# Two mixers in one fused block: projections gathered at the front as three products of rounded parts, finer streams, and a step order for each engine

## The chip, the cores and the metric

The kernel runs on one core of one Trainium2 chip. The metric is the device time of one execution in microseconds, the median of the runs shown. Smaller is better.

## What is computed

A transformer-like block over 1024 positions of width 1024, all in fp32, followed by a second block. The part that matters here is the first block's two mixers, which both read a projection `p` of the normalised and modulated input `h`:

```
h = rmsnorm(x, norm_g) * (1 + scale) + shift
p = h @ w_in                                     # 1024 x 1024 by 1024 x 4224
y_rwkv = rwkv7_group(p[..., :RWKV_COLS], ...)    # 8 heads of 64, r k v, decay, iclr, gate
y_sb   = stick_breaking_group(p[..., RWKV_COLS:], sb_norm_g)   # 8 heads of 64, q k v, gate
x = x + gate * (concatenate([y_rwkv, y_sb]) @ w_out)
...
def step(state, inp):                            # RWKV-7, over 1024 positions
    sa = einsum('bhij,bhj->bhi', state, -kk_t)
    state = state * w_t + sa * b_t + v_t * k_t
    y_t = einsum('bhij,bhj->bhi', state, r_t)
...
log_1m = where(mask, log_sigmoid(-z), 0)         # stick breaking, z = q k / 8, strictly causal
after  = cumsum(log_1m, reverse=True) - log_1m
attn   = where(mask, exp(log_sigmoid(z) + after), 0);  o = attn @ v
```

Behind it come the output projection, a gated linear attention over latent and context positions, its output projection, and a convolutional feed-forward layer. None of these is touched apart from the names of some semaphores.

## The kernel before

The program is a row of stages, each with one function per engine: prologue (modulation vector, normalisation, transposition of `x` into `hT`), mixers, output projection, the second block's mixer, and its feed-forward layer. The change concerns the prologue's end and the mixers stage.

The input `hT` is 8 tiles of 128 channels by 1024 positions. A column tile of `w_in` (`ct`, 33 of them: r, k, v and gate of the RWKV mixer, its one low-rank tile, and q, k, v and gate of stick breaking) is 128 x 1024. Its product with `hT` is a step `proj` (or `gate`) for each half `t` of 512 positions, cut in two halves of 4 products (`part`, then the rest), with fp32 operands. The results go from PSUM through ScalarE (ACT) into the tiles that use them; a projected r, k or v lands in the one tile `raw` and is mixed with its shifted self on VectorE (DVE).

Both mixers go through their 8 heads as 4 pairs `ht`. For RWKV a pair's *preparation* (`prep_steps`: low-rank products, normalisation, decay scans) is followed by its *chain* (`chain_steps`): in each half `hf` of 512 positions, a triangular inverse of 128 x 128 tiles by doubling (`inv`, `lvl`, `lvl2`, `lvl3`: products on PE, a copy `ub` on ACT, masked copies into `tb` and `ttb` on DVE), then four chunks in which the state moves on (`c1`, `c2`, `c3`, with the DVE copies `xs`, `sa` and `state` between the products). Stick breaking (`stick_steps`) goes through 12 items (query block, key half) for each pair, both heads in one step: scores (`s1`, tiles `tile_sk`, `tile_sq`, into two PSUM banks of their own), exponentials and logarithms on ACT, three DVE steps `sw` with a scan, transposes (`s2`, of `z`), and the product with the values (`s3`, from `attn_t` and `tile_svt`). A fourth stream, `modulation_steps`, multiplies the modulation weights `w_ada`.

The order comes from `scheduled`: it takes the four streams, and a table of costs for each step's parts (`model1`), and lays the steps out in one row, `order1`, the stream with the most work left first among the steps that could start by the time the PE is free. Every engine then runs through this one row: PE, ACT, DVE and the SyncE queue (SP), which loads the weights, each do their parts of the steps in the row's order. All PSUM results but the scores and the stick-breaking sum share five banks in rotation. Weights pass through a ring of four buffers (`W`). Finished pairs are written to DRAM (`mix_kept`) by GpSimd (POOL).

The line of nearly every PE row is that of the helper `mm`, L341.

Of the kernel before, what the change touches and what calls it, by code (L numbers as in the profile page):

```python
# [9 lines left out]
F32 = mybir.dt.float32  # L10
# [157 lines left out]
def scheduled(streams, model, banks, ring, urgent, weights=lambda step: (None, 0, False), slots=1, load=0.0):  # L168
# [10 lines left out]
    free = dict.fromkeys(("PE", "ACT", "DVE", "POOL"), 0.0)  # L179
# [69 lines left out]

def numbered(order, banks, n=0):  # L250

    nth, first, seen = {}, {}, {}
    for step in order:
        assert step not in nth, step
        nth[step] = seen.get(step[0], 0)
        seen[step[0]] = nth[step] + 1
        first[step] = n
        n += banks.get(step[0], 0)
    return nth, first, n


def build(nc, x, cols, fconst, iconst, lora_w, ctx, w_ada, w_in, w_out, w_ada2, w_hg, w_hgo, w_up, w_down, out):
    with ExitStack() as stack:
# [41 lines left out]

        mix_dram = nc.dram_tensor("mix_kept", [KT, P, SEQ], F32).ap()
        x_dram = nc.dram_tensor("x_kept", [TT, P, D], F32).ap()
        mix_kept = [sem(f"mix_kept{k}") for k in range(KT)]
# [40 lines left out]
        def mod_source(b, k, half):  # L349
# [6 lines left out]
        hT = sb("hT1", [P, KT, SEQ], st=s1)  # L356
        lora = sb("lora", [P, 4 * P], st=s1)
        raw = sb("raw", [P, SEQ + 1], st=s1)
        TILES = ("zt", "v", "mneg", "tmp", "r0", "r1", "k0", "k1", "a0", "a1", "kk0", "kk1", "vt0", "vt1",
                 "bo0", "bo1", "ktok", "btok", "yt", "sq", "sk", "sv", "svt")  # L360
        T = {n: sb(f"tile_{n}", [P, SEQ], st=s1) for n in TILES}
        zbuf = [[sb(f"z{h}{i}", [P, BANK], st=s1) for i in range(2)] for h in range(2)]
        attn_t = [sb(f"attn_t{h}", [P, BANK], st=s1) for h in range(2)]
        lt, mt, rb, rk, tb, ttb, ub = ([sb(f"{n}{h}", [P, BANK], st=s1) for h in range(2)]
                                       for n in ("lt", "mt", "rb", "rk", "tb", "ttb", "ub"))
# [3 lines left out]
        in_chunk = sb("in_chunk", [P, SEQ], BF16, st=s1)  # L369
# [9 lines left out]
        rstd_set, xs_set, turned, h_dve, h_act = (sem(n) for n in ("rstd_set", "xs_set", "turned", "h_dve", "h_act"))  # L379
        ic_set = sem("ic_set")  # L380
        ada_tiles = [T[n] for n in ("zt", "v", "mneg", "tmp", "ktok", "btok", "yt", "sq", "sk", "sv", "svt")] + [raw[:, 1:SEQ + 1]]
# [35 lines left out]

        def prologue_pool(g):
# [4 lines left out]
            for b in (*lt, *mt, *rb, *rk):  # L423
                g.e.memset(b, 0.0).then_inc(cells_set, 1)
# [4 lines left out]
        def prologue_scalar(a):  # L429
# [6 lines left out]
            for g in range(NB):  # L436
# [9 lines left out]
                a.e.activation(cells_of, cells_of, ACT.Exp, scale=-0.5).then_inc(rstd_set, 1)  # L446
                a.wait_ge(rstd_set, g + 1)
# [3 lines left out]
            for u in range(1, NB * KT, 2):  # L451
                g, k = divmod(u, KT)
                a.wait_ge(turned, u + 1)
                a.e.activation(hT[:, k, bank_cols(g)], bank[1 + u % 7], ACT.Identity, scale=gain1[:, k:k + 1],
                               bias=mod1[:, k:k + 1]).then_inc(h_act, 1)

# [26 lines left out]
        def prologue_vector(v):  # L483
# [15 lines left out]
            v.wait_ge(mod1_out, 3)  # L499
            for u in range(0, NB * KT, 2):  # L500
                g, k = divmod(u, KT)
                v.wait_ge(turned, u + 1)
                v.e.tensor_scalar(hT[:, k, bank_cols(g)], bank[1 + u % 7], gain1[:, k:k + 1], mod1[:, k:k + 1],
                                  ALU.mult, ALU.add).then_inc(h_dve, 1)
            v.mark(v.e.memset(raw[:, 0:1], 0.0))
# [11 lines left out]

        def prep_steps():
            for t in range(NB):
                yield from halves("proj", IN_Z, t)  # L520
            yield ("tanh",)
            for ht in range(4):
                if ht >= 2:
                    yield ("need", ("chain", ht - 2))
                for ct in (IN_R, IN_K, IN_V):
                    for t in range(NB):
                        yield from halves("proj", ct + ht, t)
# [6 lines left out]
                yield ("kmix", ht)  # L534
                yield ("rsum", ht)
# [6 lines left out]
        def chain_steps():  # L542
            for ht in range(4):
                yield ("need", ("prep", ht))
                for g in range(NB):
                    yield ("ktok", ht, g)
                for g in range(NB):
                    yield ("btok", ht, g)
                for hf in range(2):
                    yield ("inv", ht, hf, 0)  # L550
# [10 lines left out]
                    for h in range(2):  # L561
                        yield ("lvl3", ht, hf, h)
                    for i in range(4):
                        for kind in ("c1", "c2", "c3"):
                            yield (kind, ht, hf, i)
                yield ("done", ("chain", ht))
                yield ("ysum", ht)
# [2042 lines left out]
```

## Time and profile before

| | |
|---|---|
| median of 3 runs | 3423.33 us (3422.33 to 3428.26) |
| the profiled execution | 3428.4 us, its span 3426.6 us |
| prologue, to the first projection | 47.6 us |
| mixers stage, first projection to last result | 47.6 to 1317 us |
| output projection | 1334 to 1455 us |
| second block's mixer and its output projection | 1476 to 2670 us |
| feed-forward layer | 2685 to 3427 us |
| PE busy, DVE busy, ACT busy over the span | 86%, 50%, 31% |

Busy shares are averages over stages with different limits. A row of a window table gives the stretch, its length, then each engine's busy time in it with the number of instructions, the mean TensorE clock that was granted (1 is 2.4 GHz) and the DMA share. An fp32 product leaves two PE records, a product of rounded parts one.

### The profile page before, as it was taken

The numbers are of one execution on the slowest core, as the hardware profiler recorded it, in microseconds if no ns is written. First come the engines' busy times: TensorE is split into PE (matmuls) and PEld (weight loads), VectorE is DVE, ScalarE is ACT, GpSimd is POOL, SyncE is SP. The second block draws the span as 40 slices with busy tenths as digits, with TensorE's granted clock in tenths as the row PEclk, the third lists the DMA queues.
The fourth block names the chain that finished last, engine by engine and source line by source line (L and its number), as shares of the span: only waits on it lengthen the run. The fifth ranks groups of instructions, "written<-read, shape, count | busy, mean of one in ns | idle before, by whom it ended". The sixth has DMA issues, their size and how long they took to land.

```text
span 3426.6 us, 36883 instructions
## 1 busy us (share of the span) xinstructions
PE 2941.2 (86%) x15412; PEld 2123.9 (62%) x15412; DVE 1710.4 (50%) x2651; ACT 1066.8 (31%) x1704; POOL 54.3 (2%) x107
## 2 busy tenths in 40 slices
PE   6988899899889887938879789787796899999995
PEld 3345646754665663436757668666544788888884
DVE  1254724841673562243643634526313576676675
ACT  3223323331442341243433424425213212222212
POOL 0000000000000000000000000000000000000000
PEclk9989999899899997968989889899798899999997
DMA  5224210001001003010001010010111111111101
GB/s 199 84 101 141 75 37 25 1 25 37 1 1 37 7 1 153 38 48 25 20 25 37 19 37 26 13 49 20 69 54 37 43 37 56 56 37 56 56 31 49
DMA packets 43797, 159.86 MB, mean 47 GB/s; under 512 B 4848, under 2 KB 5232, under 8 KB 43632
## 3 DMA queue, kind: packets, MB, share of 16 engines
q1 hardware_dynamic: 40464, 145.97, 12.2%
q0 software_dynamic: 3168, 11.54, 0.8%
q8 instruction: 122, 2.00, 0.2%
q14 instruction: 43, 0.35, 0.0%
HBM read 141.76 MB, written 15.73 MB: 46 GB/s over the span
## 4 chain that ended last, share of the span: by engine, by line
PE 77%; DVE 11%; ACT 6%; issue 3%; DMA 2%; SPq 1%; POOLq 0%; DVEq 0%; POOL 0%; ACTq 0%
PE bank L341 75%; PE bank L903 1%; DVE z L1119 1%; DMA w<-w_ada 1%; DVE states_hi L2038 1%; DVE w_r L1938 1%; PE bank L1749 1%; DVE X L1908 1%; DVE z L1126 0%; DMA raw<-w_ada 0%; DVE ot L1931 0%; DMA ow<-w_out 0%; ACT L334 0%; DMA ht<-mix_kept 0%; ACT z L1298 0%
## 5 line engine op out<-in xcount | busy, mean ns | idle before, releaser
L341 PE MATMUL bank<-hT,w 128*128 128x512 f32 x1056 | 467.0, 598 | 5.5 <-DMA w<-w_in 3.8
L341 PE MATMUL bank<-X_r,wp 128*128 128x512 f32 x1408 | 435.2, 390 | 0.0
L341 PEld LDWEIGHTS bank<-hT,w 128*128 128x128 f32 x1056 | 198.9, 192 | 247.9 <-issue 238.9
L341 PEld LDWEIGHTS bank<-X_r,wp 128*128 128x128 f32 x1408 | 265.6, 189 | 55.5
L341 PE MATMUL bank<-h_low,wh 128*128 128x512 f32 x640 | 262.7, 410 | 23.9 <-DVE w_r L1938 23.9
L341 PE MATMUL bank<-hT_low,wp 128*128 128x512 f32 x704 | 275.6, 391 | 6.9 <-DVE hT_low L2414 6.9
L341 PE MATMUL bank<-h_high_r,w_r 128*128 128x512 f32 x640 | 255.1, 399 | 0.0
L341 PE MATMUL bank<-h_high_r,wh 128*128 128x512 f32 x640 | 254.5, 398 | 0.0
L341 PE MATMUL bank<-wd,fa 128*128 128x512 f32 x1056 | 244.8, 393 | 10.2 <-issue 9.0
L341 PEld LDWEIGHTS bank<-wd,fa 128*128 128x128 f32 x1056 | 200.1, 190 | 53.2 <-issue 9.4
L1410 DVE TENSOR_TENSOR prod<-bank,rows 128x512 f32<-128x512 f32 x208 | 142.5, 685 | 180.0 <-PE bank L341 180.0
L341 PEld LDWEIGHTS bank<-h_low,wh 128*128 128x128 f32 x640 | 124.0, 194 | 53.8 <-DVE w_r L1938 28.3
L341 PEld LDWEIGHTS bank<-hT_low,wp 128*128 128x128 f32 x704 | 132.8, 189 | 35.0 <-DVE hT_low L2414 7.3
L341 PEld LDWEIGHTS bank<-h_high_r,wh 128*128 128x128 f32 x640 | 123.6, 193 | 27.6
L341 PEld LDWEIGHTS bank<-h_high_r,w_r 128*128 128x128 f32 x640 | 124.3, 194 | 24.4 <-issue 0.7
L1412 DVE TENSOR_TENSOR h_high<-h_high,prod 128x512 f32<-128x512 f32 x192 | 132.9, 692 | 6.7
L2494 ACT ACTIVATE fraw<-bank 128x512 f32<-128x512 f32 x88 | 52.2, 594 | 226.5 <-PE bank L341 226.5
L1271 ACT ACTIVATE ub<-bank 128x512 f32<-128x512 f32 x96 | 56.7, 596 | 166.7 <-PE bank L341 166.7
L341 PE MATMUL bank<-tb,lt 128*128 128x128 f32 x768 | 104.7, 288 | 2.1 <-DVE tb L1045 1.1
L341 PE MATMUL bank<-ttb,ub 128*128 128x128 f32 x768 | 101.6, 276 | 3.6 <-ACT ub L1271 3.6
L1055 DVE COPY_PREDICATED tb<-ic,bank 128x512 f32<-128x512 int8 x80 | 58.4, 731 | 92.0 <-PE bank L341 91.9
L341 PEld LDWEIGHTS bank<-tb,lt 128*128 128x128 f32 x768 | 95.6, 199 | 12.4 <-issue 5.7
(435 smaller groups left out, 4842.0 us busy)
## 6 DMA issues: line engine op xcount, KB each, us to landing
w<-w_ada SPq DMA_DIRECT2D x60, 512.0 KB, 4.6
w<-w_up SPq DMA_DIRECT2D x44, 512.0 KB, 3.8
w<-w_hg SPq DMA_DIRECT2D x40, 512.0 KB, 3.7
w<-w_in SPq DMA_DIRECT2D x33, 512.0 KB, 4.0
w<-w_down SPq DMA_DIRECT2D x22, 512.0 KB, 3.7
mixT<-mix_kept SPq DMA_DIRECT2D x8, 512.0 KB, 7.3
X<-x SPq DMA_DIRECT2D x8, 512.0 KB, 13.0
x_kept<-X POOLq DMA_DIRECT2D x8, 512.0 KB, 2.9
```

The source lines that it names most:

```text
L341: return t.e.matmul(o, lhsT, rhs, start=start, stop=stop, skip_group_check=True)
L903: i = t.e.transpose(R.ap(n + h)[:, tile_cols(j)], zbuf[h][b % 2][:, tile_cols(j)], C["ident"])
L1055: v.e.copy_predicated(quad(tb[h]), rep(M[f"low{m}"]), quad(R.ap(n))).then_inc(R.empty(n), 1)
L1119: written[h] = v.mark(v.e.tensor_tensor_scan(back, one.broadcast_to([P, width]), back, first, ALU.mult, ALU.add))
L1271: a.e.activation(ub[h], R.ap(n), ACT.Copy).then_inc(R.empty(n), 1)
L1410: v.e.tensor_tensor(prod[g], Q.ap(n), gate_row[:, bank_cols(g)], ALU.mult).then_inc(Q.empty(n), 1)
L1412: v.e.tensor_tensor(X[:, t, bank_cols(g)], X[:, t, bank_cols(g)], prod[g], ALU.add).then_inc(x_sum, 1)
L1749: i = t.e.transpose(Q.ap(n)[:, tile_cols(j)], src[:, tile_cols(c)], C["ident"])
L1908: i = v.e.tensor_tensor_scan(b[:, at:at + CTX][:, ::way], chunk_start, lf[:, at:at + CTX][:, ::way], 0.0, ALU.mult, ALU.add)
L1938: v.e.tensor_tensor(split_low(key), W.ap(key), split_high(key).bitcast(F32), ALU.subtract).then_inc(w2_low, 1)
L2038: i = v.e.scalar_tensor_tensor(out=to, in0=at[:, c, :], scalar=dec[part][:, GROUP * g + c:GROUP * g + c + 1], in1=Q.ap(n + odd)[:, tile_co ...
L2494: a.e.activation(fraw[:, 1 + g * BANK:1 + (g + 1) * BANK], Q.ap(n), ACT.Copy).then_inc(Q.empty(n), 1)
```

## The change

- The prologue no longer writes `hT`. It makes `h1_high`, the value rounded to the reduced format fp32r, and `h1_low`, the rest, one ACT copy and one DVE subtraction for each of 16 pieces of 128 x 512 more than before. A step `ws` does the same to each weight tile (ACT copy into `w1_part`, DVE subtraction back into the ring's buffer).
- Each of the 528 fp32 products becomes three products of parts (weight high by rest, weight rest by high, high by high).
- All 33 column tiles are projected first. Those of pair 0 of RWKV are used at once; the other 29 are written to DRAM (`ahead_kept`) by POOL, gates already through their sigmoid, and read back by SP (`back`) when needed. Every other stream but the first pair's preparation and the modulation waits for the end of all projections (`all_ahead`).
- The streams become eleven: the inverse and the chain of states are two streams with two sets of `mt`, `rb`, `rk`, `ttb`; the end of a pair (`y_steps`) is one of its own with two tiles `yt`; stick breaking is one stream for each head (`head_steps`), and two more for loading and finishing.
- `timed` takes the place of `scheduled` in this stage. It lets the parts of a step start by engine, the earliest first, and gives back a row of steps for each engine. PE, DVE and ACT follow their own rows, SP and POOL rows sorted by the planned times.
- The 14 zeroed tiles of the inverse are zeroed by POOL after the last projection (8 of them in the prologue before), since they share memory with `h1_high` and `h1_low`.

The diff, cut to its core:

```diff
+def timed(streams, model, banks, ring, weights, slots, load):
...
+        heads = [(max(t, free[parts[i][0]]), most, n, None) for n, (k, step, parts, i, t, most) in enumerate(flight)]
+        for k, l in enumerate(lists):
+            if at[k] < len(l) and l[at[k]][0] != "need":
+                t = begin(k)
+                if t < math.inf:
+                    heads.append((max(t, free[model(l[at[k]])[1][0][0]]), -left[k][at[k]], len(flight), k))
...
+        t, most, n, k = min(heads, key=lambda h: h[0:3])
...
+        k, step, parts, i, _, most = flight[n]
+        engine, us, *table_of = parts[i]
+        if table_of and table_of[0] != table:
+            us, table = us + 1.3, table_of[0]
+        free[engine] = t + us
+        order[engine].append(step)
...
+                a.wait_ge(h_dve, u // 2 + 1)
+                a.wait_ge(h_act, u // 2 + 1)
+                for at in (u - 1, u):
+                    a.e.activation(h1_high[:, at % KT, bank_cols(g)], h1_whole(at), ACT.Copy).then_inc(h_high, 1)
...
+            def rest_of_h(u):
+                for at in (u, u + 1):
+                    g, k = divmod(at, KT)
+                    v.wait_ge(h_high, at + 1)
+                    v.e.tensor_tensor(h1_low[:, k, bank_cols(g)], h1_whole(at), h1_high[:, k, bank_cols(g)].bitcast(F32),
+                                      ALU.subtract).then_inc(h_low, 1)
...
+        def all_ahead():
+            for ct in AHEAD:
+                yield ("need", ("used", ct))
...
+        def inverse_steps():
+            yield from all_ahead()
             for ht in range(4):
                 yield ("need", ("prep", ht))
...
+        def head_steps(h):
+
+            for ht in range(4):
+                yield ("need", ("queries", ht))
+                yield ("s1", ht, *STICK[0], h)
...
             if kind in ("s1", "sw", "s2", "s3"):
                 width = item_shape(*step[2:4])[1] / BANK
...
-                    "s1": lambda: (["stick", "z", item], [("PE", 0.1 + 0.86 * width), ("ACT", 0.9 + 2.7 * width)]),
...
-                    "s3": lambda: ([item], [("PE", 0.1 + 0.9 * width)]),
...
+                    "s1": lambda: ([("z", h), item, ("see", ("from", SB_K + step[1]))],
+                                   [("PE", 0.1 + 0.43 * width), ("ACT", 0.45 + 1.35 * width)]),
...
+                    "s3": lambda: ([("turned", h), ("see", "values")], [("PE", 0.1 + 0.45 * width)]),
...
-        order1 = scheduled([chain_steps(), prep_steps(), stick_steps(), modulation_steps()], model1, BANKS1, 5,
-                           lambda left, since: -left, weights1, 4, 4.0)
-        nth1, first1, r_uses = numbered(order1, BANKS1)
+        by1, at1 = timed([inverse_steps(), chain_steps(), y_steps(), split_steps(), prep_steps(), ahead_steps(), query_steps(),
+                          stick_steps(), head_steps(0), head_steps(1), modulation_steps()], model1, BANKS1, 5, weights1, 4, 4.0)
...
-            for step in order1:
+            for step in by1["PE"]:
...
-                        i = mm(t, R.ap(n), W.ap(("in", ct))[:, tile_cols(k)], hT[:, k, bank_cols(g)], k == 0, k == KT - 1)
+                        high, low = h1_high[:, k, bank_cols(g)], h1_low[:, k, bank_cols(g)]
+                        mm(t, R.ap(n), w[:, tile_cols(k)], low, k == 0, False)
+                        mm(t, R.ap(n), rest[:, tile_cols(k)], high, False, False)
+                        i = mm(t, R.ap(n), w[:, tile_cols(k)], high, False, k == KT - 1)
...
+                    if ht == 0 and hf == 0:
+                        g.wait_ge(*last_ahead)
+                        for i, kept in enumerate(ahead_kept):
+                            g.wait_ge(kept, 16 * len(KEPT[i::2]))
+                        for b in (*lt, *mt[0], *rb[0], *rk[0], *mt[1], *rb[1], *rk[1]):
+                            g.e.memset(b, 0.0).then_inc(cells_set, 1)
```

What this does to the engines' rows. First PE where a pair's inverse ends and its chain of states begins, before (`tb`, `ttb`, `ub`: the inverse; `state`, `xs`, `sa`: the chain; `z`, `tile_sk`: stick breaking, with `bank1` head 0 and `bank2` head 1):

```order
L341 MATMUL bank4<-ttb0,ub0 128x128 x4
L341 MATMUL bank5<-ttb1,ub1 128x128 x4
L341 MATMUL bank6<-state0,tile_kk1 128x128
L341 MATMUL bank6<-tile_vt1,mt0 128x64
L341 MATMUL bank6<-tile_vt1,mt1 128x64
L341 MATMUL bank7<-xs,ttb0 128x64
L341 MATMUL bank7<-xs,ttb1 128x64
L341 MATMUL bank1<-tile_sk,tile_sq 128x512
L341 MATMUL bank2<-tile_sk,tile_sq 128x512
L903 MATMUL bank3<-fc,z00 128x128 x3
L903 MATMUL bank4<-fc,z10 128x128 x3
L341 MATMUL bank5<-tile_vt1,tile_ktok 128x128
```

PE at the like place after the change (`ttb0`, `ttb1` now carry the set's number ahead of the head's; `w1,cz1` is modulation):

```order
L430 MATMUL bank2<-tile_sk,tile_sq 128x512
L430 MATMUL bank6<-tb1,lt1 128x128 x4
L430 MATMUL bank7<-ub0,ttb10 128x128 x4
L430 MATMUL bank3<-ttb10,ub0 128x128 x4
L1023 MATMUL bank4<-fc,tile_k1 128x128 x4
L1171 MATMUL bank5<-fc,z00 128x128 x3
L1171 MATMUL bank6<-fc,z10 128x128 x3
L430 MATMUL bank7<-ub1,ttb11 128x128 x4
```

```order
L430 MATMUL bank3<-xs,ttb00 128x64
L430 MATMUL bank3<-xs,ttb01 128x64
L430 MATMUL bank4<-tb0,lt0 128x128 x4
L1171 MATMUL bank5<-fc,z01 128x128 x4
L430 MATMUL bank0<-attn_t0,tile_svt 64x128 x4
L430 MATMUL bank6<-tile_vt1,tile_ktok 128x128
L430 MATMUL bank6<-sa,tile_btok 128x128
L430 MATMUL bank7<-tile_r1,state0 128x128
```

The products of the next half's inverse now stand between those of the chain of states, and the two heads' scores and value products no longer stand side by side: a `bank1` and a `bank2` row of the scores are neighbours in 18 of 48 items (48 of 48 before), and `attn_t0` and `attn_t1` rows, which alternated within every item, now follow each other a head at a time.

DVE at the start of a pair's chain of states, before (`z` rows come in twos, one for each head; `ic` rows are masked copies of the inverse):

```order
L1129 COPY_PREDICATED z00<-ic,small 128x128
L1129 COPY_PREDICATED z10<-ic,small 128x128
L1064 MEMSET state0 128x128
L1066 COPY xs<-bank6 128x128
L978 SCALAR_TENSOR_TENSOR tile_kk0<-tile_k0,colt,tile_kk0 128x1024
L983 TENSOR_SCALAR tile_tmp<-tile_a0,colt,small 128x1024
L1069 COPY sa<-bank7 128x128
```

DVE at the like place after the change:

```order
L1336 MEMSET state0 128x128
L1329 COPY_PREDICATED tb0<-ic,bank7 128x512
L1332 COPY_PREDICATED ttb10<-ic,bank3 128x512
L1339 COPY xs<-bank4 128x128
L1278 SCALAR_TENSOR_TENSOR tile_v<-in_chunk,tile_mneg 128x1024
L1281 TENSOR_TENSOR small<-tile_v 128x8
L1283 TENSOR_TENSOR small<-small,tile_v 128x7
L1284 TENSOR_TENSOR tile_tmp<-tile_v 128x1024
L1342 COPY sa<-bank3 128x128
L1329 COPY_PREDICATED tb1<-ic,bank6 128x512
L1332 COPY_PREDICATED ttb11<-ic,bank7 128x512
```

The masked copies of the inverse (`tb`, `ttb`) now stand among the copies of the chain of states, as do the wide operations of a later pair's preparation, which stood there before too.

Last, PE at the end of the projections after the change (`h1_high` and `h1_low`: projections; `cz` and `modrow`: modulation; `tile_kk0,tile_a0`: the first scores of pair 0's inverse):

```order
L430 MATMUL bank7<-h1_low,w1_0 128x512
L430 MATMUL bank7<-h1_high,w0_r 128x512
L430 MATMUL bank7<-h1_high,w1_0 128x512
L430 MATMUL bank3<-w1,cz0 32x512 x2
L430 MATMUL bank4<-w2,cz0 32x512 x2
L430 MATMUL bank5<-w3,cz0 32x512 x2
L430 MATMUL bank6<-w0,cz0 32x512 x2
L1201 MATMUL bank7<-fc,modrow 128x64 x4
L430 MATMUL bank3<-w1,cz1 32x512 x2
L430 MATMUL bank3<-w2,cz1 32x512 x2
L430 MATMUL bank4<-tile_kk0,tile_a0 128x128
```

All 1584 projection rows, three in place of one fp32 row, now stand ahead of the first row of an inverse, a chain or a score; before, they were spread over the stage. Among them stand only the PE rows of pair 0's preparation (four low-rank products, four sums, eight transposes) and two modulation steps.

## Rows read from the trace of the kernel before

**Rows 1.** Window table, the mixers stage: stretch, length, busy by engine, clock, DMA.

```profile
47.00:1317.00 1270.00, 1143.20 (x6176) 721.69 (x6176) 623.17 (x1092) 415.93 (x778) 21.10 (x36) 0.93 0.12 40
```

**Rows 2.** Window table of the projections' instructions alone (tile hT): whole stage, one stretch.

```profile
47.00:1317.00 1270.00, 466.99 (x1056) 198.90 (x1056) 0.54 (x1) 0.53 (x1) 0.93 0.12 40
420.00:560.00 140.00, 111.72 (x256) 48.09 (x256) 0.00 (x0) 0.00 (x0) 0.99 0.11 38
```

**Rows 3.** Window table, four stretches without a projection, then the stage's last full one.

```profile
360.00:420.00 60.00, 51.74 (x410) 42.78 (x410) 46.30 (x74) 19.52 (x38) 0.00 (x0) 0.94 0.10 36
...
560.00:690.00 130.00, 114.85 (x911) 98.42 (x911) 96.95 (x172) 52.10 (x105) 2.40 (x4) 0.90 0.00 1
...
850.00:985.00 135.00, 119.74 (x935) 101.06 (x934) 96.89 (x181) 56.08 (x114) 2.55 (x4) 0.90 0.00 1
1130.00:1210.00 80.00, 68.29 (x544) 57.94 (x543) 53.27 (x115) 31.03 (x76) 2.34 (x4) 0.89 0.00 1
1210.00:1290.00 80.00, 65.78 (x405) 44.47 (x404) 50.36 (x95) 36.24 (x66) 0.00 (x0) 0.91 0.02 7
```

**Rows 4.** Waits of PE in the stage: total us, times, longest.

```profile
PE bank L341 <- DVE xs L1066: 18.6, 23, 2.7
PE bank L341 <- DVE z L1126: 12.4, 5, 4.0
...
PE bank L341 <- DVE state L1064: 9.0, 4, 2.8
PE bank L341 <- DVE sa L1069: 6.8, 11, 1.3
PE bank L341 <- DVE state L1078: 6.3, 6, 1.5
```

**Rows 5.** Chain of waits, two unbroken PE pieces: start, length (fp32 output projection; feed-forward layer).

```profile
1345.09 109.58 PE bank L341 x248
...
2684.75 678.53 PE bank L341 x2984
```

**Rows 6.** Timeline, PE: start, length, names, records.

```profile
130.13 1.12 PE L341 MATMUL bank<-tile_zt,lora 64*128 64x512 f32 x2
...
643.52 1.06 PE L341 MATMUL bank<-ub,ttb 128*128 128x128 f32 x8
644.41 1.06 PE L341 MATMUL bank<-ttb,ub 128*128 128x128 f32 x8
645.40 1.16 PE L341 MATMUL bank<-tile_kk,tile_k 64*128 64x128 f32 x16
646.49 2.05 PE L341 MATMUL bank<-tb,lt 128*128 128x128 f32 x16
...
1272.79 1.13 PE L341 MATMUL bank<-tile_sk,tile_sq 64*128 64x512 f32 x4
...
1278.31 1.09 PE L341 MATMUL bank<-attn_t,tile_svt 128*64 128x128 f32 x16
```

**Rows 7.** Timeline: the stage's start; then the second block's split of its input.

```profile
41.70 5.83 ACT L454 ACTIVATE hT<-bank,small 128x512 f32<-128x512 f32 x8 [13.72 <-DVE small L497]
...
47.63 18.69 PE L341 MATMUL bank<-hT,w 128*128 128x512 f32 x43 [0.92 <-DVE hT L503]
...
1483.38 0.63 ACT L2097 ACTIVATE h_high_r<-ot 128x512 fp32r<-128x512 f32 x1 [1.48 <-DVE ot L1931]
1484.05 0.69 DVE L1933 TENSOR_TENSOR h_low<-ot,h_high_r 128x512 fp32r<-128x512 f32 x1 [0.69 <-ACT h_high_r L2097]
```

**Rows 8.** Tile w_r, the second block's split weights: the DVE subtraction, and PE's waits for it.

```profile
L1938 DVE TENSOR_TENSOR w_r<-w,wh x40: 1203/1224/1226, 1519.3 to 2455.5; 128x1024 fp32r<-128x1024 f32 x40
...
  PE bank L341: 52.1, 17
```

**Rows 9.** Timeline, POOL: two zeroed tiles; DMA issues: a finished pair written.

```profile
1.40 0.98 POOL L424 MEMSET lt<- 128x512 f32 x2
...
mix_kept<-tile_yt POOLq DMA_DIRECT2D x4, 512.0 KB, 2.9
```

More of the change, by code:

```diff
@@ L178, in scheduled @@
     order, done, held = [], set(), {}
-    free = dict.fromkeys(("PE", "ACT", "DVE", "POOL"), 0.0)
+    free = dict.fromkeys(("PE", "ACT", "DVE", "POOL", "SP"), 0.0)
     ready, seen, out, table = {}, {}, [], None
@@ L615, in model1 @@
             kind = step[0]
[L616 to L625 removed]
+            if kind == "ws":
+                return [("w", step[1])], [("ACT", 1.1), ("DVE", 1.2)]
@@ new lines, in model1 @@
+            if kind == "back":
+                ct = step[1]
+                lane = ("raw", SHIFTED.index(ct) % 2) if ct in SHIFTED else "values" if SB_V <= ct < SB_G else ("from", ct)
+                return [lane], [("SP", 4.0)]
+            if kind == "shift":
+                return ["prep", ("raw", SHIFTED.index(step[1]) % 2)], [("DVE", 2.3)]
+            if kind in ("part", "proj", "keep"):
+                ct, g = step[-2:]
+                if kind == "part":
+                    return [("see", ("w", ct))], [("PE", 2.75)]
+                parts = [("PE", 2.75), ("ACT", 0.6)]
+                if kind == "keep":
+                    return [], parts + ([("DVE", 0.7)] if ct in range(IN_G, SB_Q) or ct >= SB_G else [])
+                return [("raw", SHIFTED.index(ct) % 2)], parts
@@ L637, in model1 @@
             heads = [("head", 0), ("head", 1)]
+            slot = ("slot", (2 * step[1] + step[2]) % 2) if kind in ("inv", "lvl3", "c1", "c2", "c3") else None
             return {
@@ L686, in build @@
         obank, zbank = bank[0], bank[1:3]
-        SHIFTED = [IN_Z] + [ct + ht for ht in range(4) for ct in (IN_R, IN_K, IN_V)]
         for s in order1:
-            if s[0] == "part" and s[3] == 0:
-                W.plan(("in", s[2]), w_in[s[2]])
-                W.used(("in", s[2]), R.full(first1[s[1], s[2], 1]))
+            if s[0] == "ws":
+                ct = s[1]
+                W.plan(("in", ct), w_in[ct])
+                W.used(("in", ct), R.full(first1["keep" if ct in KEPT else "proj", ct, 1]))
             if s[0] == "mod":
@@ L1114, in mixers_vector @@
                     elif part == 1:
-                        for h, w in enumerate(bufs):
-                            v.wait_ge(v.own, written[h])
-                            back = w[:, 0:width][:, ::-1]
-                            first = 0.0 if kc == qb // 4 else later_sum[h]
-                            written[h] = v.mark(v.e.tensor_tensor_scan(back, one.broadcast_to([P, width]), back, first, ALU.mult, ALU.add))
+                        v.wait_ge(v.own, written[h])
+                        back = w[:, 0:width][:, ::-1]
@@ L1198, in mixers_scalar @@
[L1198 to L1206 removed]
+                    at = SHIFTED.index(ct)
```

760 lines of the change are left out of this document (478 added, 282 removed).

## The prediction

> **What bounds the kernel now.** I read the share of busy time by engine first, then windows of the mixers stage, then what PE waits for in it, then single rows. The stage lasts 1270 us of the 3426.6 us span, with PE busy 1143.2 us, DVE 623.2 and ACT 415.9 [rows 1]. PE is the bound, and 126.8 us of the stage are its idle time. The projections hold 467.0 us of PE [rows 2], so the rest of the work holds 1143.2 - 467.0 = 676.2. The reader should see that projections are what fills PE: between 420 and 560 us they are 111.7 of 140 us [rows 2], while in the four stretches without any PE is busy for 51.74 + 114.85 + 119.74 + 68.29 = 354.6 of 405 us, 87.6%, at a granted clock of 0.89 to 0.94 [rows 3] (a mean of the two levels, 1 for 2.4 GHz and 0.5 for 1.2). In those stretches DVE is busy for 293.4 us, 72.4%, so the two engines hand work to each other and neither is full. Of PE's idle time, the copies `xs`, `sa` and `state` of the chain of states hold 18.6 + 9.0 + 6.8 + 6.3 = 40.7 us, and one DVE step of stick breaking 12.4 [rows 4].
>
> The change takes the filler away from the long part of the stage, puts it in front, and must then run everything else without it. So I cost a front (projections) and a rest.
>
> **The front.** Today the first projection starts at 47.6 us, 5.9 us after the first piece of `hT` [rows 7]. Now each of the 16 pieces needs also a rounding on ACT and a subtraction on DVE. The second block does the same at 0.63 and 0.69 us [rows 7]. DVE then has 5.8 + 16 x 0.69 = 16.9 us of work, ACT 5.8 + 16 x 0.63 = 15.9, side by side. Behind it comes the first weight tile's split, 1.2 us on DVE [rows 8] and about as much on ACT before it. That is 41.7 + 16.9 + 2.4 = 61 us; I take 62, a loss of 14 us, and nothing covers it but two modulation steps.
>
> One product of rounded parts costs 678.53 / 2984 = 0.2274 us where such products run unbroken, an fp32 one 2 x 109.58 / 248 = 0.884 [rows 5]. 528 x 0.884 = 467, what the stage shows [rows 2]. Now it is 1584 x 0.2274 = 360 us, 107 less. The Trainium skill (TensorE: Matmul & The Clock Gate, section Back-to-back issue gap) gives about 131 ns for a 512-column product in a sustained stream, by which the front would be 153 us shorter and the time 3171 us. The trace does not agree (227 ns for this very kind), so I give that reading under one chance in a hundred.
>
> Among the projections PE also has pair 0's eight 512-wide rows, at 1.12 us alone [rows 6] 9 us, and the transposes and two modulation steps, some 3 us. The 33 weight splits (40 us of DVE, as much of ACT) lie beside 360 us in which these engines have little else, and two buffers of rounded weights give each 10.9 us. The 29 results written out, 512 KB each, land 2.9 us after their issue [rows 9] and have two buffers too. I cost both at nothing; without that cover it is the fifth case below. The front ends at 62 + 360 + 12 = 434 us.
>
> **The seam.** The inverse's zeroed tiles wait for the last result to land, 2.9 us, then for 14 memsets of 0.49 us on POOL, 6.9 [rows 9]: 10 us. In that time PE has the modulation rows that the order shows there. Between 0 and 10 us are lost; I take 6. The rest starts at 440 us.
>
> **The rest.** PE's 676.2 us lose the 12 that went to the front and gain what the split heads cost. A lone 64-row product of 512 columns takes 1.12 us and the pair of both heads 1.13 [rows 6], so the second head has been free. Of 48 items 18 keep their heads as neighbours; 30 pay one more product each, 384 columns wide on average (per pair of heads six items of 512, two each of 384, 256 and 128): 30 x 0.884 x 0.75 = 20 us. The value products show the same: 16 records take 1.09 us, where 8 of full width take 1.06 [rows 6]. A head by itself pays for 0.75 x 0.89 us more per item: 48 x 0.67 = 32, less 19 places where one head's last product lies beside the other's first (4 us), so 28. Last, a change between product shapes costs: 644.41 to 645.40 is 0.99 us where 643.52 to 644.41 is 0.89, and the way back from 645.40 to 646.49 is 1.09 for 0.89 us of columns, together 0.3 [rows 6]. The order has 78 runs of score rows where there were 48, and 77 runs of value rows for 48: 59 x 0.3 = 18 us. Sum: 676 - 12 + 20 + 28 + 18 = 730 us of PE.
>
> DVE's demand is at most its 623 us of today, since the splits lie in the front; over the length found below that is 80%, above the 72.4% that it reaches now, so PE alone does not decide.
>
> How much longer than 730 us the rest takes depends on the share that PE stays busy. At today's 87.6% it is 833 us; with no idle time, 730. What speaks for more: the 53.1 us of waits named above, 42% of all idle, belong to places where the order now puts other streams' rows (the inverse among the chain of states, one head's products while the other's scan runs). With the waits of one head for its twin added, I take half of the idle share as gone: 93.8%, 730 / 0.938 = 778 us. The stage ends at 440 + 778 = 1218 instead of 1317 us: 99 us less. Nothing behind it changes in work or order. The profiled execution took 3428.4 us, so 3329 for its like; it stands 5 us above the median, so **3324 us**.
>
> **The rivals.** *The own orders buy nothing:* PE stays at 87.6%, 833 us, the stage ends at 1273, 44 us less: 3379. For it speaks that PE and DVE both carry more of the rest than now, and the five shared banks still rotate in one order.
>
> *They pay in full:* PE at 97% with the clock near 0.95, which shortens 730 to 730 x 0.90 / 0.95 = 692; 713 us, 164 less: 3259. For it speak eleven streams instead of four; against it, DVE would be at 87%, which no stretch in [rows 3] shows (77% at best).
>
> *Slower, by rows that are planned too tight:* the new table costs a lone score product of 512 columns at 0.53 us and a lone value product at 0.55, half of the 0.884 and 0.89 that the rows give. The plan is then about 66 us short on PE, and as each engine's row is fixed, DVE and ACT stand at steps whose input is late while others are ready, and PE in turn at full banks. It decides when PE's share falls under 730 / 877 = 83%. The stage's last stretch, 1210 to 1290, is at 82% today [rows 3]. At 78%: 936 us, 59 more: 3482. Against it: today's row, with one order for all, is more rigid.
>
> *No change, by the clock:* the rest has no long run of wide products any more. Today's stretches of that kind are granted about 0.90, those with projections 0.99 [rows 2, 3]. If it fell to 0.80, 730 would become 821, and at 93.8% 876 us: 1 us less, 3422. The Trainium skill (same page, section Loop structure matters more than you think) says that the loop nest settles whether products stay at the full clock, and that scattered ones run cold; that speaks against gathering the dense products in one place. The rows bear out a drop to 0.90, not to 0.80.
>
> *The front starves:* in the second block PE waited 52.1 us on 40 such weight splits [rows 8]. At that rate 33 cost 43 us: 3367. There DVE was busy with other steps; here it is not.
>
> **How the numbers follow.** Chances: forecast 0.50, own orders buy nothing 0.17, pay in full 0.14, slower 0.10, clock 0.05, starved front 0.04. Faster by more than 0.2% (7 us, about what a measurement of this kernel can tell from no change) holds the first three and the last, 0.85; within it the clock's case, 0.05; slower 0.10. The range leaves out the slower case, half of the clock's and the best third of "in full": 3245 to 3420 us.
>
> **What would show it.** In the profile after: three-product rows unbroken from about 62 to 434 us at 0.227 us each and a clock near 1; PE idle under 10 us at the seam; from there to the stage's end about 778 us with PE busy 93 to 94%, DVE about 75 to 80%, a clock of 0.90 or more; waits for `xs`, `sa` and `state` well under 40 us; score and value products together some 48 us more of PE. Wrong would make it: a rest longer than 877 us, a clock near 0.8 in it, or gaps among the projections.

## The result

The change makes the kernel faster: 3380.49 us (3378.91 to 3382.18), where the kernel before took 3425.8 us on the same chip. The ratio is 0.9869 (95% interval 0.9851 to 0.9886): 45 us, 1.3%. The prediction was 3324 us (102 less), in a range of 3245 to 3420. The sign and the range held; the gain is less than half of the forecast. The time lies almost on one of the rivals (own orders buy nothing, 3379), but the experiments show that this rival's reason is not what happened.

### The profile page after: what moved, and what is told of

Its sections match the earlier page's. It is cut to its first block, busy times and chain, and to the rows that moved or that the text cites. A ratio compares the mean times of both kernels' runs of the same rounds, so it can differ in the third digit from the quotient of the medians.

```text
span 3379.6 us, 38170 instructions
## 1 busy us (share of the span) xinstructions
PE 2909.2 (86%) x15940; PEld 2264.4 (67%) x15940; DVE 1769.5 (52%) x2701; ACT 1109.8 (33%) x1737; POOL 75.6 (2%) x142
## 4 chain that ended last, share of the span: by engine, by line
PE 77%; DVE 12%; ACT 5%; issue 2%; DMA 1%; SPq 0%; POOL 0%; POOLq 0%; DVEq 0%; ACTq 0%
PE bank L430 75%; PE bank L1171 1%; DVE z L1389 1%; PE bank L2036 1%; DVE w_r L2225 1%; DVE states_hi L2325 1%; DVE X L2195 1%; DMA ow<-w_out 0%; ACT L423 0%; DVE ot L2218 0%; DMA w<-w_ada 0%; DVE z L1380 0%; PE bank L1023 0%; DVE z L1395 0%; DMA ht<-mix_kept 0%
## 5 line engine op out<-in xcount | busy, mean ns | idle before, releaser
L430 PEld LDWEIGHTS bank<-X_r,wp 128*128 128x128 f32 x1408 | 265.5, 189 | 55.5
L430 PE MATMUL bank<-h_low,w 128*128 128x512 f32 x528 | 209.7, 397 | 2.1 <-DVE w_r L1217 2.1
L430 PE MATMUL bank<-h_high,w 128*128 128x512 f32 x528 | 209.2, 396 | 0.0
L430 PE MATMUL bank<-h_high,w_r 128*128 128x512 f32 x528 | 207.3, 393 | 0.0
L430 PE MATMUL bank<-tb,lt 128*128 128x128 f32 x768 | 113.6, 302 | 12.2 <-DVE xs L1339 6.1
L430 PEld LDWEIGHTS bank<-tb,lt 128*128 128x128 f32 x768 | 102.9, 212 | 27.9 <-issue 24.5
L1217 DVE TENSOR_TENSOR w_r<-w,w 128x1024 fp32r<-128x1024 f32 x33 | 40.3, 1222 | 154.1 <-ACT w L1466 154.1
L430 PEld LDWEIGHTS bank<-h_low,w 128*128 128x128 f32 x528 | 99.2, 188 | 31.2 <-DVE w_r L1217 5.5
```

The lines of the kernel that those rows point to most:

```text
L430: return t.e.matmul(o, lhsT, rhs, start=start, stop=stop, skip_group_check=True)
L1217: v.e.tensor_tensor(w_rest[W.at["in", ct] % RING], W.ap(("in", ct)), w1_part[at % 2].bitcast(F32), ALU.subtract).then_inc(w_low, 1)
```

## The profile after

The window table of the kernel after (columns as in [rows 1]): the front, the rest up to the last long PE row, the rest up to the next stage, and the rest with the seam, from the last projection's end to the stage's last result.

```profile
59.00:436.00 377.00, 374.43 (x1594) 297.56 (x1595) 68.86 (x70) 79.51 (x108) 15.01 (x28) 1.00 0.25 90
436.00:1256.00 820.00, 724.46 (x5094) 559.36 (x5093) 592.84 (x1043) 362.94 (x676) 32.77 (x53) 0.90 0.17 58
436.00:1273.00 837.00, 728.67 (x5104) 560.87 (x5102) 600.34 (x1049) 369.42 (x686) 33.83 (x55) 0.90 0.17 58
441.30:1268.30 827.00, 723.37 (x5081) 556.82 (x5080) 596.29 (x1045) 367.56 (x682) 33.30 (x54) 0.90 0.17 58
```

The front is full (374.4 of 377 us at clock 1.00). The rest holds about the PE work that was forecast (730), 723.4 us, but takes 827 us for it, a share of 87.5%. (Windows that begin at 436 us hold some 5 us of the front's end as well; to the last long row the share is 88.3%, to the next stage 87.1%.) The timeline has the front's first row, a piece of its end, and the stage's last result on DVE:

```profile
59.28 0.50 PE L430 MATMUL bank<-h_low,w 128*128 128x512 f32 x1 [1.64 <-DVE w_r L1217]
...
437.08 0.39 PE L430 MATMUL bank<-h_low,w 128*128 128x512 f32 x1
...
440.78 0.39 PE L430 MATMUL bank<-h_high,w_r 128*128 128x512 f32 x1
441.01 0.40 PE L430 MATMUL bank<-h_high,w 128*128 128x512 f32 x1
441.34 2.77 PE L430 MATMUL bank<-w,cz 128*32 128x512 f32 x12
445.44 1.05 PE L430 MATMUL bank<-w,cz 128*32 128x512 f32 x4 [1.34 <-DMA w<-w_ada]
448.82 0.69 PE L1201 MATMUL bank<-fc,modrow 64*128 64x64 f32 x4 [2.32 <-DVE modrow L1427]
451.42 1.94 PE L430 MATMUL bank<-w,cz 128*32 128x512 f32 x8 [1.91 <-issue]
...
466.37 1.74 PE L430 MATMUL bank<-tile_sk,tile_sq 64*128 64x256 f32 x4 [5.88 <-DVE z L1395]
468.04 2.29 PE L430 MATMUL bank<-tb,lt 128*128 128x128 f32 x9
...
1266.39 1.90 DVE L1416 TENSOR_TENSOR tile_sg<-tile_sg,tile_sv 128x1024 f32<-128x1024 f32 x1
```

The stage ends at 1268.3 where it ended at 1317: 48.7 us less, and the span shrinks by 47 (3426.6 to 3379.6). So the gain lies in this stage, and with it the miss.

What PE waits for in the rest (total us, times, longest), to be read against [rows 4]:

```profile
PE bank L430 <- DVE z L1395: 24.4, 12, 5.9
PE bank L430 <- ACT attn_t L1589: 11.6, 13, 2.5
PE bank L430 <- DVE xs L1339: 9.7, 10, 6.1
PE bank L1171 <- ACT z L1582: 7.3, 5, 2.1
PE bank L430 <- DVE attn_t L1405: 6.4, 5, 3.6
PE bank L430 <- DVE tile_yt L1357: 6.3, 2, 4.1
PE bank L1171 <- DVE tb L1329: 5.1, 2, 4.6
PE bank L430 <- DVE state L1351: 4.7, 3, 1.6
...
PE bank L430 <- DVE sa L1342: 1.7, 3, 1.1
```

The waits of the chain of states (`xs`, `state`, `sa`) went down as planned. The four of stick breaking are now 24.4 + 11.6 + 7.3 + 6.4 = 49.7 us: for a score bank (`z` L1395), for the turned products, which are the transposes as ACT copies them out (`attn_t` L1589), for the attention out of ACT (`z` L1582), and for the turned products that DVE copies out (`attn_t` L1405). Before they were 12.4 + 11.7 + 5.9 + 0.9 = 30.9, as the groups of PE of the kernel before show (busy, mean ns of one, then the idle time before them and its releasers):

```profile
L341 PE MATMUL bank<-tile_sk,tile_sq 64*128 64x512 f32 (+3 forms) x192 | 55.5, 662 | 12.4 <-DVE z L1126 12.4
L903 PE MATMUL bank<-fc,z 128*128 128x128 f32 x288 | 53.6, 336 | 6.8 <-ACT z L1312 5.9 <-ACT raw L1199 0.8
L341 PE MATMUL bank<-attn_t,tile_svt 128*64 128x128 f32 x576 | 45.2, 296 | 16.0 <-ACT attn_t L1319 11.7 <-issue 3.0 <-DVE attn_t L1136 0.9
```

The same three groups after:

```profile
L430 PE MATMUL bank<-tile_sk,tile_sq 64*128 64x512 f32 (+3 forms) x192 | 86.1, 602 | 24.4 <-DVE z L1395 24.4
L430 PE MATMUL bank<-attn_t,tile_svt 128*64 128x128 f32 x576 | 81.5, 297 | 14.6 <-ACT attn_t L1589 11.6 <-DVE attn_t L1405 2.8
L1171 PE MATMUL bank<-fc,z 128*128 128x128 f32 x288 | 55.2, 315 | 15.3 <-ACT z L1582 7.3 <-DVE tb L1329 5.1 <-ACT ub L1542 1.1
```

Score and value products take 86.1 + 81.5 where they took 55.5 + 45.2: 67 us more, now that most heads stand without their partner.

## Experiments

Each kernel starts from the changed one unless the text says otherwise. Differences to the changed kernel are those of the ratios to the kernel before, times 3426 us; the intervals of the ratios reach some 5 to 8 us to either side.

**Loss of cover: the old kernel with a quarter of its projections (e8).** Why did PE's share not rise?

```diff
-                    for k in range(0, 4) if kind == "part" else range(4, KT):
+                    for k in (0,) if kind == "part" else (KT - 1,):
                         i = mm(t, R.ap(n), W.ap(("in", ct))[:, tile_cols(k)], hT[:, k, bank_cols(g)], k == 0, k == KT - 1)
```

> The kernel before the change with six of the eight products of each projection left out (of 1056 rows 264 stay), orders and all else as they are, so that the output is not the reference's. 350 us of PE's 1143 us of work in the stage go. Theory 'no cover lost' (the share of the stretches that hold no projections, 87.6%, is what the rest of the work has by itself): the stage takes 793 us of work at 88 to 90%, 880 to 905 us in place of 1270, time 3425 - 365 to 3425 - 390, about 3045. Theory 'the projections were the cover' (their products stood where the other streams wait): the share falls to 80 to 84%, the stage takes 945 to 990 us, time 3100 to 3145.

Measured: 3135.91 us, ratio 0.9152 (0.9137 to 0.9167). The stage as one window:

```profile
47.00:1023.00 976.00, 815.96 (x5384) 572.16 (x5384) 620.40 (x1092) 413.96 (x778) 20.50 (x35) 0.89 0.15 52
```

The projections that are left in it (tile `hT`):

```profile
47.00:1023.00 976.00, 134.30 (x264) 49.83 (x264) 0.29 (x1) 0.28 (x1) 0.89 0.15 52
```

PE's busy time fell by 1143.2 - 816.0 = 327 us, the stage by only 294. Idle time rose from 126.8 to 160, and the share fell to 83.6%. That is the second reading: the projections were cover. What the old streams reach with most of it gone is 83.6%, not the 87.6% of the four stretches in [rows 3]. It would be less with none: 134.3 of the 816.0 us are still projections.

**One order for all engines (e2).** Do own orders buy anything?

```diff
         order1 = list(at1)
+        by1 = {e: [s for s in order1 if e in [p[0] for p in model1(s)[1]]] for e in by1}
```

> Edit: TensorE, VectorE and ScalarE all run the steps in one order, that of the steps' planned beginnings, in place of an order each; nothing else changes. Theory 'own orders buy nothing': 3380 within 7 us. Theory 'own orders buy something, and what they bought was lost again because the projections are no longer there to fill PE': slower, PE's share of the rest 83% or less in place of 87%, rest 878 us in place of 836, time about 3420 or more.

Measured: 3482.43 us, ratio 1.0154 (1.0139 to 1.0169): 98 us slower than the changed kernel and slower than the kernel before. The window of the rest, and PE's longest waits in it:

```profile
436.00:1373.00 937.00, 782.58 (x5140) 596.41 (x5138) 602.35 (x1049) 373.44 (x687) 34.15 (x54) 0.86 0.15 52
```

```profile
PE bank L430 <- DVE z L1396: 75.5, 35, 6.4
PE bank L430 <- ACT attn_t L1590: 14.4, 11, 5.0
```

The share is 83.5%, the same as in e8. The wait for score banks is three times as long: in one row DVE comes to a score bank only behind every step that begins earlier on any engine. PE's row of steps is the same, step for step, in both kernels; what e2 changes are the rows of DVE and ACT. Their own orders are what brings the rest back to 87 or 88%.

**One order from the older planner (e5).** The common order of e2 was cut from a plan that reckons with own orders. This one uses `scheduled`, which reckons with a common one.

```diff
-        by1, at1 = timed([inverse_steps(), chain_steps(), y_steps(), split_steps(), prep_steps(), ahead_steps(), query_steps(),
...
+        order1 = scheduled([inverse_steps(), chain_steps(), y_steps(), split_steps(), prep_steps(), ahead_steps(), query_steps(),
...
+                           lambda left, since: -left, weights1, 4, 4.0)
+        by1 = {e: [s for s in order1 if e in [p[0] for p in model1(s)[1]]] for e in ("PE", "ACT", "DVE")}
+        at1 = {s: (float(i), float(i)) for i, s in enumerate(order1)}
```

> Edit: the same streams and prices as the changed kernel, but ordered by the older planner, which makes one order for all engines and reckons with it (the common order of e2 was cut from a plan that reckons with an order for each engine). If own orders carry the whole of what e2 lost (97 us), this one is near 3470. If e2 only lost by a plan that did not fit it, this one is near the changed kernel, 3380 to 3400, and own orders buy next to nothing. In between, 3420 to 3440, each has half.

Measured: 3609.36 us, ratio 1.0541 (1.0518 to 1.0563), far outside what either reading gave. Its projections end at 551 us. The front up to 436 us, and the rest from 551 to the stage's end:

```profile
59.00:436.00 377.00, 332.31 (x1378) 243.58 (x1379) 92.58 (x103) 77.98 (x101) 10.79 (x20) 0.94 0.32 110
551.00:1484.00 933.00, 771.29 (x4877) 578.28 (x4876) 568.48 (x988) 359.30 (x667) 34.32 (x54) 0.80 0.08 28
```

Its time is no clean price of a common order, since its front starves (332 of 377 us busy) and ends 110 us late. But its rest alone takes 933 us, at a share of 82.7%, about as long as the 937 us of e2, although it holds over 200 PE records fewer. So the doubt about e2 is smaller: this plan, made for one order, does not do better.

**Shorter items of stick breaking (e4).** Is the idle time that is left a matter of PE's order, or of how long an item takes from score to attention?

```diff
-                    a.mark(a.e.activation(w, zbank[h][:, 0:width], ACT.Abs))
-                    a.settle()
-                    a.mark(a.e.activation(w, w, ACT.Exp, scale=-1.0))
+                    a.mark(a.e.activation(w, zbank[h][:, 0:width], ACT.Exp, scale=-0.5))
...
-                        if on_diag:
-                            v.wait_ge(v.own, written[h])
-                            written[h] = v.mark(v.e.copy_predicated(w[:, diag], M["le"], zero.broadcast_to([P, P])))
```

> Left out, so that the output is not the reference's: ScalarE's absolute value (the exponential is taken from the score bank at once) and VectorE's first masking of the diagonal block. PE's work stays as it is; ScalarE loses 96 instructions of 0.48 us, VectorE 64 of 0.30 us, and an item of the stick breaking is 0.5 to 0.8 us shorter from score to attention. Theory 'PE's order and work': 3380 within 7 us. Theory 'the stick breaking's length': the waits of PE behind the stick breaking (score bank 24, turned products 18, attention 7 us) fall by a fifth to a half, 10 to 25 us faster.

Measured: 3354.01 us, ratio 0.9776 (0.9761 to 0.979): 32 us faster with PE's program untouched, more than the second reading gave. The same window, from 436 us to the last long PE row:

```profile
436.00:1225.00 789.00, 708.35 (x5084) 547.91 (x5083) 573.09 (x979) 313.43 (x578) 32.73 (x53) 0.92 0.17 60
```

Idle time fell from 95.5 to 80.7 us, and PE's own busy time by 16.1, at a granted clock of 0.92 for 0.90. PE's four waits behind stick breaking went from 49.7 to 22.3 + 7.4 + 7.1 + 4.4 = 41.2 us. So work of ACT and DVE does reach PE, and about half of what it gives shows as shorter PE work at the higher clock. How much of it is the shorter item, and how much the work that ACT and DVE no longer have, this run does not separate.

**The planner's prices (e1).** The planner books 556 us of PE work for the rest, and 653 of DVE (86% of its 760 us); the trace shows 729 and 600. The orders were laid for a stage that DVE bounds.

```diff
-                                   [("PE", 0.1 + 0.43 * width), ("ACT", 0.45 + 1.35 * width)]),
+                                   [("PE", 0.13 + 0.88 * width), ("ACT", 0.45 + 1.35 * width)]),
...
-                    "s3": lambda: ([("turned", h), ("see", "values")], [("PE", 0.1 + 0.45 * width)]),
+                    "s3": lambda: ([("turned", h), ("see", "values")], [("PE", 0.09 + 0.88 * width)]),
...
-                "c3": lambda: (["c", slot], [("PE", 1.3), ("DVE", 0.8), ("ACT", 0.3)]),
+                "c3": lambda: (["c", slot], [("PE", 2.07), ("DVE", 0.8), ("ACT", 0.3)]),
```

> Edit: only the planner's PE costs are changed, to what the trace of the changed kernel shows for each step (a score product 0.13 + 0.88 per full width where 0.1 + 0.43 stood, a value product 0.09 + 0.88 where 0.1 + 0.45 stood, a doubling level 1.04 and 1.95 where 0.9 and 1.8 stood, the chain's three steps 0.96, 0.59 and 2.07 where 0.5, 0.3 and 1.3 stood), and the two loads of the gates are booked on their tiles. The planner's PE sum for the rest of the stage rises from 556 to 717 us, beside 729 us in the trace. Theory 'wrong prices' (the orders were laid for a DVE-bound stage, so PE stands idle where the plan thought it had time): PE's share of the rest goes from 87% to about 94%, the rest falls by 55 us, time about 3325. Theory 'the streams themselves' (the share is set by how long each stream's steps take one after the other, whatever order is laid): no change, 3380 within 10 us.

Measured: 3362.03 us, ratio 0.9801 (0.9786 to 0.9815): 23 us faster than the changed kernel, between the two readings. The same window, from 436 us to the last long PE row:

```profile
436.00:1233.00 797.00, 702.98 (x5073) 544.87 (x5072) 587.96 (x1037) 369.75 (x681) 30.34 (x53) 0.92 0.16 57
```

The first reading's reason did not hold: idle time stays at 94 us and the share at 88.2%. What fell is busy time, by 21 us, with a clock of 0.92 and, in the plan, 26 score products beside their partner for 18. The planner, given true prices, itself lays the rest out in 839 us. So even this planner, by its own reckoning, did not find the 778 us of the prediction in these streams.

**Both heads in one stream (e3).**

```diff
-        def head_steps(h):
+        def head_steps():
...
+                for h in range(2):
+                    yield ("s1", ht, *STICK[0], h)
                 for n, item in enumerate(STICK):
                     for part in range(3):
+                        for h in range(2):
+                            yield ("sw", ht, *item, h, part)
```

> Edit: the two heads' streams of the stick breaking become one stream which takes both heads at each step, with the buffers and banks by head as they are; 32 of 48 score products then have their partner next to them in PE's order where 18 had. Theory 'PE-bound': each of the 14 pairs gained gives back 0.6 us of score and about as much of value product, some 18 us of PE work less, about 20 us of time, 3360. Theory 'the stick breaking's waits': the heads hold each other up, PE's waits for score banks and turned products grow by more than the pairs give back, 3400 or more.

Measured: 3389.96 us, ratio 0.9884 (0.9868 to 0.9901), within the uncertainty of the changed kernel. Up to the last long row:

```profile
436.00:1255.00 819.00, 690.31 (x5045) 538.15 (x5042) 591.68 (x1042) 384.53 (x696) 32.22 (x52) 0.90 0.16 57
```

PE's work falls by 34 us, more than was expected, and its idle time rises by 33. Neither reading holds alone. The pairs give back what they were priced at and more (score products 86.1 to 72.7 us, value products 81.5 to 71.1), and PE's waits for score banks and for turned products out of ACT grow (24.4 to 29.9 and 11.6 to 24.2 us).

**Partners side by side, heads apart (e7).** e1, and the planner prefers and prices a partner:

```diff
+                    near = 1.5 if order["PE"] and now[0] in ("s1", "s3") and order["PE"][-1][0:4] == now[0:4] else 0.0
+                    heads.append((max(t, free[model(now)[1][0][0]]) - near, -left[k][at[k]], len(flight), k))
...
+        if engine == "PE" and step[0] in ("s1", "s3") and order["PE"] and order["PE"][-1][0:4] == step[0:4]:
+            us *= 0.3
```

> Edit: e1's PE costs, and the planner knows that a score or value product right behind its partner costs 0.3 of its price, and takes the partner first where it could start within 1.5 us: 40 of 48 score pairs and 36 of 48 value pairs stand together (18 and 18 in the changed kernel), in two streams by head as before. The planner's rest is 821 us where e1's was 839. Theory 'work': PE's work of the rest falls by some 35 us as in e3, its share stays at e1's 88%, the rest falls from e1's 797 to about 760, 3325. Theory 'waits': as in e3 the share falls by as much as the work, 3360 within 8 us.

Measured: 3356.96 us, ratio 0.9802 (0.9783 to 0.982), the same as e1. To the last long row:

```profile
436.00:1229.00 793.00, 682.29 (x5065) 539.46 (x5064) 585.51 (x1041) 362.88 (x675) 32.28 (x53) 0.92 0.17 59
```

Work falls by 21 us against e1 and idle time rises by 17. Theory "waits" holds: less work on PE alone does not shorten the rest here. PE's waits for turned products out of ACT go from 12.9 us in e1 to 28.2.

**The other head's copies on ACT (e9).** e7, with one engine's row relieved:

```diff
-                    "s2": lambda: ([item, ("turned", h)], [("PE", 0.09 + 0.56 * width), ("DVE" if h else "ACT", 0.15 + 0.45 * width)]),
+                    "s2": lambda: ([item, ("turned", h)], [("PE", 0.09 + 0.56 * width), ("ACT", 0.15 + 0.45 * width)]),
```

> Edit: e7, and the second head's turned products are copied out by ScalarE like the first head's, not by VectorE (48 copies of 0.55 us, before which VectorE stood idle for 42 us in the changed kernel), in the plan and in the engines' programs. Work of PE unchanged. Theory 'the length of the stick breaking decides' (e4): VectorE's row is freed of 27 us of work and of a place where it waits, items get shorter, 10 to 20 us faster than e7, about 3340. Theory 'ScalarE takes over the wait': the copies now stand in ScalarE's row before exponentials of the other head, 3357 within 7 us.

Measured: 3337.87 us, ratio 0.9736 (0.972 to 0.9752): 23 us faster than e7 and 46 faster than the changed kernel, the first reading. To the last long row:

```profile
436.00:1215.00 779.00, 675.43 (x5106) 537.32 (x5105) 567.62 (x994) 385.26 (x729) 32.85 (x53) 0.93 0.18 61
```

The rest is 14 us shorter to here and ends 18 us sooner, half of the 14 us as idle time (110.7 to 103.6) and half as PE work (682.3 to 675.4, at a clock of 0.93 for 0.92). With e10 it is the best version that was run, and it fits e4. But the copies moved in the plan too, and the planner laid every row anew: PE's order of e9 is not that of e7. So the run does not separate what the lighter row of DVE gives from what the new order gives.

**The seam's zeroing (e6), and all together (e10).**

```diff
-                        for b in (*lt, *mt[0], *rb[0], *rk[0], *mt[1], *rb[1], *rk[1]):
+                        for b in (*lt, *mt[0], *rb[0], *rk[0]):
                             g.e.memset(b, 0.0).then_inc(cells_set, 1)
...
+                    if ht == 0 and hf == 0:
+                        for b in (*mt[1], *rb[1], *rk[1]):
+                            g.e.memset(b, 0.0).then_inc(cells_set, 1)
```

> Edit: six of the fourteen zeroings at the seam, which only the second half of the first pair needs, move behind GpSimd's first four copies of the identity. The first level product may then start 5.6 us earlier. If the seam's zeroing is on the path, 3 to 6 us faster than the changed kernel (3375 to 3378); if the order of PE behind the seam is what holds it (it waited 5.9 us for a score bank there), within 2 us.

> Edit: e9 with e6's later zeroing. If the two are independent, e9 less 3 to 8 us; if the seam is held by the order behind it, as e9 within 3 us.

Measured: e6 3377.3 us, ratio 0.9855 (0.9838 to 0.9873); e10 3338.41 us, ratio 0.974 (0.9726 to 0.9755). Neither differs measurably from its base; e6 is 5 us faster by the ratios, which is within the noise and within the first reading's range, so its time does not decide. e10 lies within 2 us of e9, as the second reading has it. In e6 PE's rows at the seam are:

```profile
464.79 1.75 PE L430 MATMUL bank<-tile_sk,tile_sq 64*128 64x256 f32 x4 [4.62 <-DVE z L1395]
466.47 3.78 PE L430 MATMUL bank<-tb,lt 128*128 128x128 f32 x16
```

The first level product comes 1.6 us earlier, not 5.6: PE stands at a score bank that its order puts first. That bank waits for DVE, and DVE's row at the seam of the changed kernel stands behind POOL's work:

```profile
455.46 1.34 DVE L1319 COPY_PREDICATED lt<-ic,bank 128x512 f32<-128x512 int8 x2 [1.36 <-POOL mt L1622]
458.95 1.05 DVE L1323 COPY_PREDICATED ttb<-ic,lt 128x512 f32<-128x512 int8 x1 [2.15 <-POOL ttb L1631]
```

So the zeroing does delay the score bank, by the 1.6 us that e6 gives back; 4.62 of the 5.88 us of PE's wait remain.

## Why the prediction was right or wrong

**The start and the front** were nearly right. The first projection came at 59.3 us (forecast 62) and the last ended at 441.3 (434). The front did not starve: PE waited 2.1 us in all for split weights (`w_r`). A product costs (440.78 - 437.08) / 16 = 0.231 us, not 0.2274, which makes 6 of the 10 us by which the front is longer. The Trainium skill (TensorE: Matmul & The Clock Gate, section Back-to-back issue gap) gives 131 ns for a 512-column product in a stream; the 231 ns of these rows do not agree, and the measurement decides.

**The seam** cost 1.34 + 2.32 + 1.91 + 5.88 = 11.5 us instead of 6, and its longest wait is for a score bank, of which the zeroing explains 1.6 us (e6).

**The work of the rest** was about right: 723.4 us against 730. Score and value products grew by 67 us, where the forecast had 20 + 28 and 18 for shape changes.

**The share of the rest is the step that failed:** 93.8% forecast, 87.5% measured. At 93.8% the 723.4 us would take 771 us, 783 with the seam's 11.5; with the seam they took 827. The forecast left 6 us of idle time in the seam and 778 - 730 = 48 behind it, and there are 103.6 in all. The stage's end was forecast for 1218 and came at 1268.3, 50 us late: 7 of them by the front's end, the other 43 behind it (827 us instead of 784).

The step had two errors. First, its base. It took 87.6% as what the rest does without projections, and argued only from there upwards. Those stretches were a choice from a schedule that had projections to put where other streams wait. With three quarters of that cover gone the old streams reach 83.6% (e8), and the new ones under one order 83.5% (e2). At 83.6% the rest would take 723.4 / 0.836 = 865 us. Second, the upward step. Half of the idle time was to go because 53.1 us of named waits would be covered. The chain's waits did fall, from 40.7 us to 9.7 + 4.7 + 1.7 = 16.1. But those of stick breaking rose from 30.9 to 49.7 us. The reading that fits the runs is that covering a wait in PE's order does not make its producer faster: when the cover runs out, PE stands at the next producer. With PE's row the same, the orders of DVE and ACT alone move the time by 98 us (e2), and less work for them shortens it (e4; e9 fits, but has a new order too).

**The rival "own orders buy nothing"** gave 3379 us, and its share of 87.6% is nearly the measured one; its reason was wrong all the same, so it came out by luck. One common order costs 98 us (e2), so own orders are worth about that here. Two things that the rival left aside nearly cancel, the lost cover and the own orders' gain. By e8's share they would be 865 - 826 = 39 us (826 is 723.4 us at 87.6%) and 865 - 827 = 38, an estimate that leaves the clock out; by e2, with its lower clock, the own orders' gain is more than twice that. That both are there is shown; how large each is stays open.

**"Rows planned too tight"** found a true fault, prices at half of the rows' cost, but not its effect. Putting the prices right, which also lays PE's row anew, gives 23 us (e1), and the idle time does not move. **The clock's rival** did not occur in this kernel: 0.90 in the rest, as in [rows 3]. Its 0.80 is what the same steps were granted in e5's order. **"Pay in full"** expected DVE at 87%; it is at 72%.

What stays open is why e1 gets a higher clock at the same idle time, what of e4's gain is length and what is relief of ACT and DVE, and what of e9's gain is its new order.

## What to carry to other kernels

Before you take away the dense work that stands between waits, measure the rest without it. A stretch that holds no filler in a filled schedule is not that measurement; a run with the filler cut short is. Then ask of each wait that an order covers who produces its input. Here the order of the producers' rows decided 98 us while PE's own row stayed the same, and a plan with 48 copies moved from one producer to the other gave 23 us, as much as true prices for the whole plan.

## What the runs showed of the hardware

The same PE work takes longer at a lower granted clock, and the clock differs by what the other engines do. The rest of the changed kernel, e4 and e2 have the same row of steps for PE. It took 724.5 us at a granted clock of 0.90, 708.4 at 0.92 and 782.6 at 0.86; busy time times clock is 652, 652 and 673. In these three the clock is lower where PE is idle longer (95.5, 80.7 and 154.4 us). Between different orders that does not hold: e3 has 128.7 us of idle time at 0.90, e7 110.7 at 0.92 and e9 103.6 at 0.93. So the idle time alone does not tell the clock.

The transposes of `z` show the two levels. For the changed kernel, e2 and e5 the line gives the shortest, median and longest record in ns.

```profile
L1171 PE MATMUL bank<-fc,z x288: 272/273/477, 508.9 to 1254.1; 128*128 128x128 f32 x144
```

```profile
L1172 PE MATMUL bank<-fc,z x288: 272/328/478, 516.8 to 1360.8; 128*128 128x128 f32 x144
```

```profile
L1173 PE MATMUL bank<-fc,z x288: 272/421/478, 653.0 to 1473.3; 128*128 128x128 f32 x144
```

Records that lie wholly in a stretch at the upper level (2.4 GHz) take 272 to 332 ns in the changed kernel, at the lower (1.2 GHz) 417 to 477. By the clock that the traces give for each stretch, 228 of the 288 lie at the upper level in the changed kernel, 179 in e2 and 102 in e5. The Trainium skill (TensorE: Matmul & The Clock Gate, section Loop structure matters more than you think) says that the loop nest settles whether products stay at the full clock; these runs agree, with the changed kernel's front at 1.00 and the rest between 0.80 (e5) and 0.92 (e1) for the same steps in different orders.
